# Running each projection's rows between the steps of the attention beside it

### What is the reference?

```python
for i in range(2):                                   # h is (2048, 1024) on each core
    h = h + 0.5 * swiglu(rms_norm(h, ...), ...)      # width 2816
    hn = rms_norm(h, norm_mix[i])
    mix = even_mixer(hn, ...) if i == 0 else odd_mixer(hn, ...)
    h = h + mix
    h = h + 0.5 * swiglu(rms_norm(h, ...), ...)
    h = h + sigmoid(rms_norm(h, ...) @ ple_gate[i]) * (p[i] @ ple_proj[i])
return rms_norm(h, final_norm)

def even_mixer(h, ...):
    qa, ka, va, qi, ki, wi, qb, kb, vb = split(h @ w_in)    # qa, ka, qi, ki, qb, kb get rope
    out_a = dsa_attention(qa, ka, va, qi, ki, wi, top_k)    # 8 heads, the 256 best keys of an indexer
    ob = diff_attention(...)                                # 4 heads, causal, difference of two softmaxes
    return concatenate([out_a, rms_norm(ob, ...)]) @ w_out

def odd_mixer(h, w_in, w_out, cos, sin):
    q, k, v = split(h @ w_in)                               # q, k get rope; 16 heads of 64
    outs, lses = dilated_branch(q, k, v, window, dilation)  # for (128,1), (512,4), (2048,16)
    return sum(softmax(lses) * outs) @ w_out
```

### What was edited?

In the second, third and fourth stage, the rows of the projection are handed to `weave` as side work of the attention, in which the steps J and R follow each other directly ("tight"). Only the first chunk's values and the norm stay ahead; in the fourth also one of two groups of values and the rows of the first two head pairs. While they run so, J, R, the value steps and B3 all use PSUM bank 7, and the accumulators of the attention rotate over banks 4 to 6, with each bank waited for by itself. The odd weights and items are put in order of head pairs. Rope tables and the buffers xb, t1, t2 and stg get places of their own in each stage; for room, mT has two buffers and not three, a16 one and not two, and fa, ob, eO and tot lie where residual tiles (H) lay, so that the second H tile is loaded after the attention. The loads of keys and values (LB) are issued before the stage, those of queries (LQ) at its start.

```diff
-ODD_ITEMS = [("KO", n) for n in range(8)] + [("QO", n) for n in range(8)]
+ODD_ITEMS = [(name, n) for n in range(8) for name in ("KO", "QO")]
...
-def rope_items(l, h, items):
+def rope_items(l, h, items, n0, n1, tight=False):
+
     a, b = 2 * h, 2 * h + 1
     prev = None
-    for n in range(len(items)):
+    for n in range(n0, n1):
         for c in (a, b):
             yield ("J", l, h, n, c)
+            if tight:
+                yield from rot(l, h, items, (n, c))
+                continue
             if prev is not None:
                 yield from rot(l, h, items, prev)
             prev = (n, c)
...
+def second_proj():
+
+    yield ("LQ", 0)
+    yield ("RT", 0, 1)
+    yield ("VM", 0, 1)
+    yield from even_values(1, 2)
+    yield from late_norm(1, 1)
+    yield ("HS", 3, 0)
+    yield ("HL", 0, 0)
+    yield ("RING", 1)
+    yield from weave(attention(0), chain(rope_items(0, 1, EVEN_ITEMS, 0, 18, True), even_values(1, 3)))
+    yield ("RING", 4)
+    yield ("HL", 1, 0)
...
+def third_proj():
+
+    yield ("LQ", 1)
+    yield ("RT", 1, 0)
+    yield ("VM", 1, 0)
+    yield from odd_values(0, 0, (0, 1))
+    yield from late_norm(5, 0)
+    yield ("HS", 1, 1)
+    yield ("RING", 1)
+    yield from weave(attention(1), chain(rope_items(1, 0, ODD_ITEMS, 0, 16, True), odd_values(0, 1, (0, 1)), [("HL", 2, 0)]))
+    yield ("RING", 4)
+    yield ("HL", 3, 0)
...
+def fourth_proj():
+
+    yield ("RT", 1, 1)
+    yield ("VM", 1, 1)
+    yield from odd_values(1, 2, (0,))
+    yield from late_norm(5, 1)
+    yield ("HS", 3, 1)
+    yield from odd_values(1, 3, (0,))
+    yield from rope_items(1, 1, ODD_ITEMS, 0, 4)
+    yield ("OL", 0)
+    yield ("OL", 1)
+    yield ("RING", 1)
+    values = chain(odd_values(1, 2, (1,)), odd_values(1, 3, (1,)))
+    more = [list(rope_items(1, 1, ODD_ITEMS, 2 * hp, 2 * hp + 2, True)) for hp in range(2, 8)]
+    values = list(values)
+    more[0] += values[0:3]
+    more[1] += values[3:6]
+    more[2] += values[6:8]
+    mix = list(odd_mix())
+    cuts = [mix.index(("RE", hp, 0)) for hp in range(8)] + [len(mix)]
+    for hp in range(8):
+        for s in weave(mix[cuts[hp]:cuts[hp + 1]], more[hp] if hp < 6 else [], 1.0):
+            yield s
...
-MAIN_US = {"G": 3.55, "D": 4.9, "O": 1.8, "P": 2.2, "NA": 0.4}
+MAIN_US = {"G": 3.55, "D": 4.9, "O": 1.8, "P": 2.2, "NA": 0.4, "BV": 1, "AV": 1, "RV": 1, "UV": 1}
+SIDE_US = {"J": 2, "R": 0.5, "VB": 2, "VO": 2, "VW": 0.5}
...
         elif k in ("J", "VW", "VB", "VO"):
-            b = ring % 4
+            b = ring % 4 if wide else 7
...
         elif k == "BV":
             if s[3] == 0:
-                A.take(s, 4, 5, 6 + s[2] % 2)
-                if A.now("acc") % 2 == 0:
-                    A.up("acc", s)
+                A.take(s, *(4 + (acc + q) % 3 for q in range(3)))
+                A.bank[s[:3]] = A.bank[s]
...
-                A.up("acc", s)
-                b = 4 + 2 * (A.now("acc") % 2)
-                A.take(s, b, b + 1)
+                A.take(s, 4 + acc % 3, 4 + (acc + 1) % 3)
+                A.bank[key] = A.bank[s]
+                acc += 2
...
-        mT = [tile("mT", [128, NTB, 128], BF16, o) for o in (48, 74, 78)]
+        mT = [tile("mT", [128, NTB, 128], BF16, o) for o in (74, 78)]
...
-        a16 = [tile("a16", [128, 2, T], F32, 146 + 16 * i) for i in range(2)]
+        a16 = tile("a16", [128, 2, T], F32, 146)
```

More of the change, by code:

```diff
@@ L137, in rope_items @@
             prev = (n, c)
-    yield from rot(l, h, items, prev)
+    if prev is not None:
+        yield from rot(l, h, items, prev)
 def rot(l, h, items, g):
@@ L151, in even_values, with first_proj @@
         yield ("VW", h, tb)
[L154 to L162, removed]
+def first_proj():
+    yield ("RT", 0, 0)
+    yield ("VM", 0, 0)
+    yield from even_values(0, 0)
+    yield from late_norm(1, 0)
+    for n, s in enumerate(rope_items(0, 0, EVEN_ITEMS, 0, 18)):
         yield s
         if n == 8:
[L165 to L174, removed]
+            yield ("HS", 1, 0)
+            yield ("X", 2)
+            yield ("X", 3)
+    yield from first_norm(2)
+    yield ("NA", 0, 2, 3)
+    yield from norm_end(0, 2)
+    yield from even_values(0, 1)
+    yield from first_norm(3)
@@ new lines, in fourth_proj @@
+def fourth_proj():
[20 more added lines that the diff above has]
+            yield s
+            if s[0] == "UV" and s[2:] == (3, 4) and s[1] < 6:
+                yield ("OL", s[1] + 2)
+        if hp == 6:
+            yield ("HL", 2, 1)
+    yield ("RING", 4)
@@ L181, in first_norm, with odd_values @@
             yield ("NA", 0, c, k2 - 1)
-def odd_values(h, c):
-    for g in range(2):
+def odd_values(h, c, groups):
+    for g in groups:
         for tb in range(4 * c, 4 * c + 4):
             yield ("VO", h, tb, g)
[L190 to L202, removed]
 def score_steps(i):
@@ L277, in attention @@
     for s in segments(segs):
[L278 to L282, removed]
+        yield s
+        if s[0] == "AE" and s[2] == 0 and s[1] + 1 < 8 * h + 8:
+            yield ("ML", s[1] + 1)
 def odd_mix():
@@ L292, in odd_mix @@
             segs.append(([("UE", hp, c, u) for u in range(n)], [("UV", hp, c, u) for u in range(n)], [(0, ("UF", hp, c)), (2, ("UG", hp, c)), (4, ("UH", hp, c))]))
[L293 to L296, removed]
-MAIN_US = {"G": 3.55, "D": 4.9, "O": 1.8, "P": 2.2, "NA": 0.4}
+    yield from segments(segs)
+MAIN_US = {"G": 3.55, "D": 4.9, "O": 1.8, "P": 2.2, "NA": 0.4, "BV": 1, "AV": 1, "RV": 1, "UV": 1}
+SIDE_US = {"J": 2, "R": 0.5, "VB": 2, "VO": 2, "VW": 0.5}
 def side_us(s):
-    cols = 128 * ktiles(s[1])
+    cols = 128 * ktiles(s[1]) if len(s) > 1 else 0
     if s[0] == "S":
@@ L308, in side_us, with weave @@
         return 0.6 + 0.0012 * cols if s[1] % 2 == 0 else 0.3
-    return {"BD": 0.003, "MK": 0.0007, "TP": 0.0005}[s[0]] * cols
-def weave(main, side):
+    if s[0] in ("BD", "MK", "TP"):
+        return {"BD": 0.003, "MK": 0.0007, "TP": 0.0005}[s[0]] * cols
+    return SIDE_US.get(s[0], 0)
+def weave(main, side, part=0.9):
     main, side = list(main), list(side)
-    whole = 0.9 * sum(MAIN_US.get(s[0], 0) for s in main)
+    if not side:
+        yield from main
+        return
+    whole = part * sum(MAIN_US.get(s[0], 0) for s in main)
     rest = sum(side_us(s) for s in side)
@@ L510, in count @@
             c = s[1]
-            sl = slot_of(6 if s[2] else 0, c)
-            A.at[("slotfree",) + s] = list(A.hfree.get(sl, []))
-            A.at[("h",) + s] = (f"hs{c}", A.now(f"hs{c}"))
+            A.at[("left",) + s] = [(name, A.now(name)) for name in LEFT]
             v = A.up(f"hl{c}", s, by=16)
@@ L588, in count @@
             if k == "J":
+                A.at[("hs",) + s] = [(f"hs{q}", A.now(f"hs{q}")) for q in range(4)]
                 A.give(b, ("xb", A.up("xb", s)), ("t1", A.up("t1", s)))
@@ L621, in count @@
         elif k == "RT":
-            A.at[("mm",) + s] = A.now("mm")
+            A.at[("before",) + s] = [(name, A.now(name)) for name in SEARCHED + ("hs0", "hs1", "hs2", "hs3", "mm", "ev", "hn", "sq")]
             for q in range(2):
@@ L630, in count @@
             A.take(s, 6, 7)
+            A.at[("before",) + s] = [(name, A.now(name)) for name in ("st0", "st1", "st2", "st3", "rp", "t2", "pm", "ev")]
             A.up("sc", s)
@@ L660, in count @@
         elif k == "LB":
-            for name in LB_AFTER:
-                A.at[(name,) + s] = A.now(name)
+            A.at[("before",) + s] = [(name, A.now(name)) for name in SEARCHED + STORED]
             h = s[1]
@@ L665, in count @@
             A.up("lvb", s, by=16)
-            A.up("lqb", s, by=16)
             A.up("lka", s, by=16 * (h + 1))
             A.up("lva", s, by=16)
+        elif k == "LQ":
+            A.at[("mm",) + s] = A.now("mm")
+            A.up("lqb", s, by=16)
             A.up("lqa", s, by=16)
@@ L716, in count @@
             A.at[("ev",) + s] = A.at[("ev", ("BV", s[1], s[2], 4 * s[1] + 3))]
[L717 to L720, removed]
+            b = A.bank["BV", s[1], s[2]]
+            A.bank[s] = b
+            A.give(b[0], ("b1", A.up("b1", s)))
+            A.give(b[1], ("b1", A.up("b1", s)))
+            A.give(b[2], ("bl", A.up("bl", s)))
         elif k == "B2":
@@ L723, in count @@
         elif k == "B3":
-            A.take(s, 6 + s[2] % 2)
+            b = ring % 4 if wide else 7
+            ring += 1
+            A.take(s, b)
             A.up("m2", s)
-            A.give(6 + s[2] % 2, ("b3l", A.up("b3l", s)))
+            A.give(b, ("b3l", A.up("b3l", s)))
             A.up("b3", s)
@@ L729, in count @@
             hp = s[1]
-            for name in OL_AFTER:
-                A.at[(name,) + s] = A.now(name)
+            A.at[("before",) + s] = [(name, A.now(name)) for name in OL_AFTER + (("na", "sq", "hn") if hp == 0 else ())]
             A.at[("ev",) + s] = A.at.get(("ev", ("UV", hp - 2, 3, 4)), 0)
@@ L752, in count @@
             A.up("om", s)
+        if k in ("B1", "AF", "AH", "UH"):
+            A.at[("rp",) + s] = A.now("rp")
```

(98 more changed lines are left out.)

167 lines of the change are left out of this document (78 added, 89 removed).

### Where does the old version spend its time?

The page is one execution under the profiler, slowest core; times in us unless marked ns, Lnnn a source line. Parts: engine busy times, 40 slices in busy tenths (PEclk is TensorE's granted clock), DMA queues, the critical chain, the costliest instruction groups (busy, mean ns, idle before and its releaser), DMA issues.

```text
span 3730.9 us, 40119 instructions; the slowest of 8 cores (3706.3 to 3730.9 us)
## 1 busy us (share of the span) xinstructions
PE 3214.8 (86%) x15008; PEld 1326.2 (36%) x15008; DVE 1694.3 (45%) x2599; ACT 1488.8 (40%) x2022; POOL 813.8 (22%) x1012
## 2 busy tenths in 40 slices
PE   6998898967798889887888899899867769999996
PEld 2443343421233333333221344344323223444442
DVE  2115676545776676614346311411437764112124
ACT  2112544247554464512788211411247763112124
POOL 0005122423111131104021000300435540000013
PEclk9999999968999989998998999999877879999998
DMA  6348333750142333357300243443652123434334
GB/s 126 71 92 187 72 69 59 163 164 6 28 75 52 61 56 71 73 126 201 94 15 6 51 72 67 77 78 70 128 134 85 57 74 57 79 64 87 68 57 121
DMA packets 125311, 306.99 MB, mean 82 GB/s; under 512 B 44352, under 2 KB 49984, under 8 KB 122816
## 3 DMA queue, kind: packets, MB, share of 16 engines
q0 software_dynamic: 55456, 190.41, 29.6%
q1 hardware_dynamic: 69664, 114.03, 9.3%
HBM read 444.97 MB, written 49.81 MB: 133 GB/s over the span
## 4 chain that ended last, share of the span: by engine, by line
PE 66%; ACT 10%; DVE 10%; DMA 6%; issue 4%; POOL 3%; SPq 1%; ACTq 0%; POOLq 0%; DVEq 0%
PE pp L1004 66%; ACT eX L1252 3%; DVE hn L1399 3%; DMA vs<-vos 2%; SPq L1748 1%; DVE tot L1396 1%; DVE eO L1396 1%; ACT rb L1252 1%; DMA fm_s<-stg 1%; POOL eO L1723 1%; ACT eO L1252 1%; ACT rdo L1252 1%; DMA qk_s<-stg 1%; POOL MO L1737 1%; DMA mt_s<-mTs 1%
## 5 line engine op out<-in xcount | busy, mean ns | idle before, releaser
L1004 PE MATMUL pp<-hn,w 128*128 128x512 bf16 x7232 | 1658.7, 386 | 90.6 <-DVE hn L1399 30.4
L1004 PEld LDWEIGHTS pp<-hn,w 128*128 128x128 bf16 x7232 | 707.7, 99 | 985.6 <-issue 105.4
L1004 PE MATMUL pp<-act,w 128*128 128x512 bf16 x2816 | 626.6, 382 | 7.1 <-DVE act L1396 7.1
L1252 ACT ACTIVATE sg<-pp 128x512 f32<-128x512 f32 x416 | 248.0, 597 | 827.7 <-PE pp L1004 824.2
L1396 DVE TENSOR_TENSOR act<-sg,pp 128x512 bf16<-128x512 f32 x352 | 241.1, 687 | 690.1 <-PE pp L1004 655.9
L1004 PEld LDWEIGHTS pp<-act,w 128*128 128x128 bf16 x2816 | 275.8, 98 | 344.4 <-issue 20.4
L1252 ACT ACTIVATE sq<-h 128x1024 bf16<-128x1024 f32 x144 | 151.1, 1055 | 583.9 <-DVE h L1399 438.1
L1399 DVE SCALAR_TENSOR_TENSOR h<-pp,h 128x512 f32<-128x512 f32 x128 | 88.5, 691 | 442.7 <-PE pp L1004 442.7
L1252 ACT ACTIVATE eX<-pp 128x1024 bf16<-128x1024 f32 (+3 forms) x296 | 265.3, 959 | 50.2 <-PE pp L1004 39.5
L1399 DVE SCALAR_TENSOR_TENSOR hn<-h,gsb,rstd 128x512 bf16<-128x512 f32 x256 | 177.4, 764 | 145.8 <-ACT rstd L1252 118.1
L1396 DVE TENSOR_TENSOR t<-pp,rope 128x512 f32<-128x512 f32 x272 | 175.6, 687 | 121.5 <-PE pp L1004 88.6
(11 more groups left out here) (115 smaller groups left out, 2720.2 us busy)
## 6 DMA issues: line engine op xcount, KB each, us to landing
w<-ffn_a_wg POOLq DMA_DIRECT2D x44, 512.0 KB, 6.6
w<-ffn_a_wu POOLq DMA_DIRECT2D x44, 512.0 KB, 8.5
w<-ffn_b_wg POOLq DMA_DIRECT2D x44, 512.0 KB, 5.8
w<-ffn_b_wu POOLq DMA_DIRECT2D x44, 512.0 KB, 7.7
w<-ffn_a_wd POOLq DMA_DIRECT2D x32, 512.0 KB, 7.2
w<-ffn_b_wd POOLq DMA_DIRECT2D x32, 512.0 KB, 7.0
hs<-h SPq DMA_DIRECT2D x6, 2048.0 KB, 10.3
h<-hs SPq DMA_DIRECT2D x6, 2048.0 KB, 15.9
```

The source lines that it names most:

```text
L1004: return pe.op(eng.matmul(out, lhsT=lhsT, rhs=rhs, start=start, stop=stop))
L1252: return act.op(eng.activation(out=out, in_=in_, func=func, scale=scale, **kw))
```

### How long did it take before?

| what | value |
|---|---|
| time, median of 3 runs (lowest, highest) | 3734.94 us (3734.2, 3740.09) |
| the profiled execution: time, span of its slowest core | 3732.53 us, 3730.9 us |
| spans of the 8 cores | 3706.3 to 3730.9 us |
| mean granted TensorE clock, core 3 | 0.930 |
| busy share of the span: PE, DVE, ACT, POOL | 86%, 45%, 40%, 22% |
| share of the chain that ended last on PE | 66% |

### What was expected?

Rows bound by TensorE, attention by latency and ScalarE; woven stages save 51, 36 and 34 us, the vO wait 10, loads cost 35: 131 - 35 = 96 us less, giving 3640 us, range 3570 to 3715.

### Did it help?

Slower: a run takes 5.0% more time than it did.

The changed kernel took 3920.1 and 3926.2 us in its undisturbed runs, against 3737.5 us (median) before: a ratio of 1.0497, 95% interval 1.0457 to 1.0536. It is slower by about 186 us, where 96 us less were forecast. (Executions in which cores of a die ran at a lower clock are left out of every comparison of times; the trace of the sixth experiment is of such a one, so its stages are read only up to the fourth, and with care.)

A forecast was written before the change was run, and what follows sets the result against it.

The forecast's parts named there:

- saving 121: Second, third and fourth stage: weaving rows into the attention makes them 200, 300 and 340 us, saving 51, 36 and 34.
- at full clock: Woven stages: TensorE does both kinds of work at full clock, giving floors of 157, 275 and 237 us.
- a stage as busy times added up, with a few waits: Woven stages: floors from TensorE's added work, 157, 275 and 237 us, raised for waits to 200, 300 and 340.
- Bank 7: Woven rows: a J behind an R waits for VectorE's multiply, 0.5 to 1.3 us for many of 36, 32 and 24 pairs.
- The accumulators: Attention of the woven stages: its accumulators keep three banks; no size of its own was given.
- The charge of 35 us for loads: All stages: keys, values and queries must land within a short head, the second H tile after the attention; costs 35 us.
- The wait for vO: TensorE's wait of 25.2 us for the first vO shrinks by perhaps 10, since fewer rows lie before it.
- The way to the slow side: Woven stages: each of 92 pairs stalls TensorE on bank 7 some 3 us; kernel about 3850 us; chance of slower 0.08.

The follow-up runs named there:

- the sixth experiment: The changed kernel, still woven, with banks 4 to 7 as one pool for accumulators, rows, value steps and B3: 3830.9 to 3836.5 us, ratio to before 1.0254.

### Why was the prediction wrong?

It forecast 3640 us and a gain of 96; the kernel took about 3923 and lost 186. In what follows J is a row's eight projection matmuls, xb ScalarE's copy of their result, R the matmul that turns it, and t1 and t2 the two multiplies of the rotation on VectorE. "Woven" means that these steps stand between the steps of the attention. The attention of the fourth stage, the odd mix, works eight head pairs, and the woven rows stand in the first six; tot and a are what VectorE makes of its accumulator banks, and vO its values, loaded from HBM.

**The main cause: weaving the rows into the attention costs 97 to 148 us instead of saving 121.** With the weaving alone taken out the kernel took about 3827 us, 97 less. The larger figure comes from the stages. The prediction added the two kinds of TensorE work at full clock (157, 275 and 237 us), added something for waits, and took 200, 300 and 340 us for what is woven. Measured against the same kernel with nothing woven, the old number of banks and the old order of the rows' multiplies (3709 us, with a wait for a store left out as well), the changed kernel's stages are longer by 16, 84, 33 and 82 us, which is the whole difference of 215 us. Of this, 41 us in the fourth stage are three accumulator banks instead of four (483.4 us against 442.7, with nothing woven), about 10 in the second a wait for a store (303.3 against 292.8), and the 16 of the first stage the order of a multiply (below). The rest, 84 - 10 + 33 + 82 - 41 = 148 us, is weaving. That split is a difference of runs and assumes that the parts add. Taking out the weaving alone gave back less, it seems because the rows then ran into that multiply's order: unwoven, VectorE waits 24 times and 33.1 us for GpSimd's add in the second stage, and woven its waits for GpSimd's add do not appear. No run weaves the rows with the old order of the multiply.

**The first step that failed: "at full clock".** The sum scaled the 118 us of attention work in the second stage by 0.74 and laid the rows on top at their own speed, as if dense work would lift the whole stage to the full clock. By its terms TensorE would be busy 164 us of the second stage and idle 51, with the head of the stage as before; it was busy 230 and idle 122. For all three stages the same sum forecasts 215, 382 and 414 us (266, 418 and 448, less 51, 36 and 34) and falls short by 289: 172 us in which TensorE was busy longer with the same matmuls, and 117 more in which it stood. The rows themselves ran slow. From the start times of its matmuls a J (eight matmuls of 512 columns) took 1.77 us on average in the stages before, the first two of a stage left out, and when woven 2.51 us in the second stage and 3.03 us in the fourth, where 18 of 24 took over 3 us although the granted clock over that stretch was 0.81. That is 36 x 0.74 + 24 x 1.26 = 57 us of the 172. The Trainium skill, "TensorE: Matmul & The Clock Gate", "Wait — 56ns, not 53.3ns?", gives 215.7 ns from start to start of such matmuls at 2.4 GHz and 426.7 ns at 1.2 GHz; by this a J would take, as an estimate, 1.73 or 3.41 us. The trace agrees: nearly all took 1.73 us unwoven, and 18 of 24 between 3.0 and 3.41 woven.

Longer busy time is not all lost time. With rows and accumulators sharing four banks, a head pair with rows took 58 us on cores at a granted clock of 0.67 and at 0.80, and in the kernel before one core ran its head pairs at 0.68 in the same 37.5 us as others at 0.82. So the clock alone does not set the length of a head pair; the waits below do, at least there.

**The second step that failed: a stage as busy times added up, with a few waits, for engines that walk one list in order.** The prediction saw that ScalarE and VectorE had room (136 us each of work in the second stage) and took room for enough. But in the woven second stage VectorE's t1 or t2 waited 110.1 us for ScalarE's xb, and in the woven part of the fourth 82.3 us, 24 times, once for every row; before, when the rows ran by themselves, no such wait stands among VectorE's. The line for the second stage (701 to 1053 us; total, times, longest):

```profile
DVE t L1450 <- ACT xb L1304: 110.1, 34, 4.5
```

The timeline of the changed kernel around 3060 us, TensorE, ScalarE and VectorE in turn (start, duration, what; in brackets the idle time before and its releaser), shows how such a wait spreads:

```profile
3062.00 0.61 PE L1053 MATMUL pp<-eO,v 128*128 128x128 bf16 x4 [1.78 <-DVE a L1654]
3062.40 3.23 PE L1053 MATMUL pp<-hn,w 128*128 128x512 bf16 x8
3065.56 0.28 PE L1053 MATMUL pp<-qO,kO 64*128 64x256 bf16 x2
3065.78 0.40 PE L1053 MATMUL pp<-eO,v 128*128 128x128 bf16 x4
3067.77 0.40 PE L1053 MATMUL pp<-eO,v 128*128 128x128 bf16 x4 [1.60 <-DVE a L1654]
```

```profile
3065.73 0.60 ACT L1304 ACTIVATE xb<-pp 128x512 bf16<-128x512 f32 x1 [4.78 <-PE pp L1053]
```

```profile
3066.43 0.69 DVE L1450 TENSOR_TENSOR t<-pp,rope 128x512 f32<-128x512 f32 x1 [2.68 <-ACT xb L1304]
3067.04 1.28 DVE L1654 COPY a<-pp 128x512 f32<-128x512 f32 x2
```

The products that end near 3062.6 could be copied out at once. But `weave` puts a side step directly behind the product, ahead of the step that copies its banks out, so in VectorE's list the row's t1 comes first; t1 waits for xb, xb for the J, and the J runs 3.2 us at the low clock. So ScalarE stands 4.78 us and VectorE 2.68 us, the copy a starts only at 3067.04, and TensorE, out of accumulator banks, stands 1.60 us behind it. One slow matmul group thus stops three engines. Whether such gaps are what keeps the clock low is not shown: no run isolates it.

**Bank 7 was rightly seen, and its price per gap was too low.** The prediction estimated 0.5 to 1.3 us for many of 92 pairs, where a J follows an R in the one bank that all rows share. In the second stage 20 such gaps sum to 29.6 us, 1.5 each; in the woven part of the fourth there are 6 with 6.8 us, in the third none. Spacing R and J by a step of the attention gave back 59 us, and letting rows and accumulators share four banks 90 us, of which up to 41 are the accumulators'. So crowding of banks and steps is a large part of what the change costs; but the last three head pairs with rows stayed at 58 us with shared banks too. The chain above is what I see left there (VectorE still waits 67.2 us for xb over the six head pairs with rows); no run removes it alone.

**The accumulators.** That the accumulators keep three banks was said and given no price. In the odd mix every product needs two, so before one pair could fill while the other was emptied. With three the second bank of each product waits for VectorE: tot and a rose from 11 to 92 us of TensorE's waits, 41 us of time without any weaving. Those 41 us show as slower matmuls and not as more idle time: in six head pairs TensorE was busy 198 us at a clock of 0.63 with three banks, 156 at 0.83 with four, and idle 54 and 69. Which of the two, wait or clock, comes first no run tells. It also corrects the picture of the clock: against the three-bank attention alone (0.67 in the head pair after the last row of the same trace) the woven rows did lift it, to 0.81, but not above what four banks gave without them.

**What the prediction did not see.** The change also moves the multiply t1 from step R to step J. The description ahead, in which J holds t1, is that of the changed kernel, and the cut of the diff there leaves this line out. With two buffers that puts it behind GpSimd's add of the row two before, which begins only after that row's R: 24 waits of up to 1.4 us in the first stage, which lasts 125 us for 109. With t1 put back the unwoven kernel fell from 3776 to 3709 us. In the whole diff it is one line that looks like bookkeeping.

**What was right.** The charge of 35 us for loads was too dark. The third stage with nothing woven got 24 us shorter, and a stand of 20 us behind a store that had queued after the loads is gone from it; the prediction's rows did not show that stand. With weaving, the three-bank rotation in the odd mix, the even rows' store wait and the order of t1 undone, the other changes gain: the kernel took 0.9919 of the time before. The wait for vO went from 25.2 to 23.0 us, not by 10. The way to the slow side that the prediction named (each of 92 pairs stalls TensorE on bank 7 for 3 us, 3850 us in all) came within 73 us of the measured time, but partly by luck: the chain it names is real, yet the gaps of J behind R sum to 36 us where it took 276, while it too took the full clock and gave the accumulators' banks no price.

### What carries over to other kernels?

Before weaving work into a stage, ask at which clock that stage runs, and price the guest at the lower of the two levels as the bad case: here a stretch with a mean of 0.81 ran 18 of 24 guest groups at or near it. With in-order engines, follow one guest step through every engine's list and see what of the host stands behind it there: spare busy time is worth nothing if the host's bank release sits behind the guest's chain. Count PSUM banks as a resource of both, and try guest steps behind that release instead of before it (no run here did). Check each operation that a diff moves to another step against the buffers it waits for, also in stages that the change is not about.

### What did the runs show that I had not expected?

- The same J takes 1.77 us alone and 3.03 us woven into the odd mix, although TensorE has more work there than before.
- In the odd mix one accumulator bank in four is worth 4.5 us per head pair (42 against 37.6 us), with all engines below 80% busy; the granted clock was 0.63 with three banks and 0.83 with four.
- A head pair can take the same time at quite different clocks: 37.5 us at 0.68 and at 0.82 before, 58 us at 0.67 and at 0.80 with rows woven.
- Two steps placed side by side or one step apart make 59 us of 3923, with the same instructions.
